# Layer 0 of a two-layer trunk: tiles of 4,4,4,4,4,3,3,3,4 blocks with alternating units

**Trace summary.** One profiled execution on the slowest core, in us unless ns is written; L12 is line 12 of the kernel. 1 busy time (PEld: TensorE's weight loads), 2 busy tenths in 40 slices (PEclk: granted clock), 3 DMA queues, 4 the chain that ended last, 5 costly groups with the idle time before them and its releaser, 6 DMA issues.

```text
span 1549.4 us, 29837 instructions; the slowest of 8 cores (1538.0 to 1549.4 us)
## 1 busy us (share of the span) xinstructions
PE 1441.2 (93%) x8424; PEld 707.3 (46%) x8424; DVE 860.1 (56%) x1597; ACT 709.7 (46%) x1398; POOL 575.9 (37%) x943
## 2 busy tenths in 40 slices
PE   3999999999999999999999799879888999999884
PEld 2444444444444444444446444434444554554442
DVE  3345455554554563563564446335746776776774
ACT  4234343342443342343333423246556677767762
POOL 2421232331331331331332322124656566566454
PEclk9999999999999999999999999998989999999987
DMA  8994315323424423332243173377787665766532
GB/s 163 174 185 88 85 45 89 103 53 78 129 30 74 130 42 69 123 49 61 82 69 123 29 129 65 127 190 140 149 178 161 187 172 158 200 165 161 157 96 82
DMA packets 158408, 177.84 MB, mean 115 GB/s; under 512 B 112312, under 2 KB 122264, under 8 KB 154536
## 3 DMA queue, kind: packets, MB, share of 16 engines
q1 hardware_dynamic: 149608, 134.12, 32.7%
q0 software_dynamic: 8208, 41.42, 17.2%
q10 hardware_dynamic: 432, 0.41, 0.1%
HBM read 122.27 MB, written 67.78 MB: 123 GB/s over the span
## 4 chain that ended last, share of the span: by engine, by line
PE 77%; DMA 5%; DVE 5%; issue 5%; ACT 4%; POOL 3%; SPq 1%; DVEq 0%; ACTq 0%; POOLq 0%
PE ps L645 40%; PE ps L725 14%; PE ps L741 12%; PE ps L823 5%; PE ps L789 3%; DMA y1s<-wpl 2%; DMA PF<-P 2%; DVE SW L1068 1%; PE ps L652 1%; ACT P L830 1%; ACT L830 1%; DMA XP<-Kc 1%; PE ps L807 1%; PE ps L809 1%; DVE SW L973 1%
## 5 line engine op out<-in xcount | busy, mean ns | idle before, releaser
L645 PE MATMUL ps<-yT,we 128*128 128x512 bf16 (+1 forms) x3456 | 694.9, 363 | 8.0 <-ACT SU L830 4.7
L645 PEld LDWEIGHTS ps<-yT,we 128*128 128x128 bf16 x3456 | 323.4, 99 | 369.8 <-issue 13.5
L741 PE MATMUL ps<-yL,w 128*128 128x512 bf16 (+1 forms) x1096 | 255.9, 386 | 1.2 <-ACT zg L830 1.2
L725 PE MATMUL ps<-wo,big 128*128 128x512 bf16 x1056 | 231.5, 380 | 3.6 <-DVE big L970 3.4
L1303 POOL TENSOR_TENSOR big<-SW,SZ 128x512 bf16<-128x512 f32 (+1 forms) x72 | 105.1, 1460 | 220.1 <-DVE SW L970 211.9
L830 ACT ACTIVATE P<-ps,nm 128x128 bf16<-128x128 f32 x512 | 145.1, 372 | 72.3 <-DVE nm L973 72.0
L970 DVE TENSOR_TENSOR h<-ps,h 128x512 f32<-128x512 f32 x130 | 89.2, 686 | 144.2 <-PE ps L725 133.3
L725 PEld LDWEIGHTS ps<-wo,big 128*128 128x128 bf16 x1056 | 103.1, 98 | 127.6 <-issue 7.8
L741 PEld LDWEIGHTS ps<-yL,w 128*128 128x128 bf16 x1096 | 105.2, 100 | 120.8 <-issue 12.6
L973 DVE SCALAR_TENSOR_TENSOR SZ<-SU,cstt,SZ 128x512 f32<-128x512 f32 (+1 forms) x144 | 101.8, 707 | 76.2 <-ACT SZ L830 65.9
L901 ACT COPY SZ<-ps 128x512 f32<-128x512 f32 (+1 forms) x72 | 39.6, 550 | 206.6 <-PE ps L645 196.5
(11 more groups left out here) (108 smaller groups left out, 1515.2 us busy)
## 6 DMA issues: line engine op xcount, KB each, us to landing
h<-x_ext SPq DMA_DIRECT2D x33, 512.0 KB, 5.7
h1d<-h SPq DMA_DIRECT2D x32, 512.0 KB, 2.9
h1d<-rowc POOLq DMA_DIRECT2D x32, 512.0 KB, 7.0
h<-h1d SPq DMA_DIRECT2D x32, 512.0 KB, 5.9
out<-h SPq DMA_DIRECT2D x32, 512.0 KB, 3.3
y1d<-y1s SPq DMA_DIRECT2D x33, 256.0 KB, 2.1
yL<-y1d SPq DMA_DIRECT2D x33, 256.0 KB, 5.0
we<-wB POOLq DMA_DIRECT2D x8, 1024.0 KB, 17.4
```

What stands on the lines that cost most here:

```text
L645: r = e.matmul(out=ps[:, b, 0:n], lhsT=wk[:, kc, :], rhs=src(kc), start=kc == 0, stop=kc == 7)
L725: r = e.matmul(out=ps[:, bk, :], lhsT=big[:, kc, 128 * st:128 * st + 128], rhs=wo[:, kc, 512 * nh:512 * nh + 512], start=o == 0, stop=o == 15)
L741: r = e.matmul(out=ps[:, b, 0:n], lhsT=wk[:, kc, :], rhs=src(kc), start=kc == 0, stop=kc == 7)
```

**Old kernel.**

| | before |
| --- | --- |
| median of 3 runs | 1555.01 us (1554.62 to 1796.36) |
| the profiled execution's own time | 1551.01 us |
| its span on the slowest core | 1549.4 us (cores 1538.0 to 1549.4) |
| TensorE busy | 1441.2 us (93%) |
| VectorE / ScalarE / GpSimd busy | 860.1 / 709.7 / 575.9 us |
| TensorE's share of the chain that ended last | 77% |
| mean granted TensorE clock, slowest core | 0.974 |

**Reference program.**

```python
def even_mixer(y, w_in, w_pool, pool_scale, conv_w, w_out):      # layer 0
    proj = y @ w_in
    u_a, gate_b, gate_c, h_c, z = jnp.split(proj, ...)
    pooled = causal_multiscale_pool(u_a.reshape(b, s, N_POOL_GROUPS, POOL_GC))
    a = jnp.einsum("bsgc,gcd->bsgd", pooled, w_pool).reshape(b, s, POOL_WIDTH) * pool_scale
    cu = gate_c * h_c
    v = conv_w[2] * cu + conv_w[1] * shift_right(cu, 1) + conv_w[0] * shift_right(cu, 2)
    bo = gate_b * v
    out = jnp.concatenate([a, bo], axis=-1) * jax.nn.silu(z)
    return out @ w_out
...
def reference(...):
    h = x
    h = h + even_mixer(rms_norm(h, norm_g[0]), ...)     # layer 0
    h = h + odd_mixer(rms_norm(h, norm_g[1]), ...)      # layer 1: sliding-window attention, gate, projection
    return rms_norm(h, final_norm_g)
```

**Modification.** The nine tiles now have 4, 4, 4, 4, 4, 3, 3, 3 and 4 blocks. In all but the first and last tile the units are taken in the order B0, A0, B1, A1, ..., B7, A7. The steps around the output projection are written for tiles of 3 and 4 blocks, so that the last two blocks of a next tile of 4 (the last one of a next tile of 3) are always transposed by DMA; only the layer-1 transposes of the tile before the last, and of the last, are on TensorE. Loads of x go by the place in the order, and the bias additions of the blocks of the tile before come at places 7 to 10 instead of units 9, 11, 13 and 15.

```diff
@@ -26,11 +26,13 @@
 HALF_PI = 1.5707963267948966
 
 
-TILE_BLOCKS = [list(range(4 * i, 4 * i + 4)) for i in range(7)] + [[28], [29, 30, 31, 32]]
+NB0 = 33
+TILE_SIZES = (4, 4, 4, 4, 4, 3, 3, 3, 4)
+TILE_BLOCKS = [list(range(sum(TILE_SIZES[:i]), sum(TILE_SIZES[:i + 1]))) for i in range(len(TILE_SIZES))]
 NT0 = len(TILE_BLOCKS)
-NB0 = 33
 UNITS = [("B", j) for j in range(8)] + [("A", c) for c in range(8)]
 KC_ORDER = list(range(8, 16)) + list(range(8))
+UNIT_ORDER = [list(range(16)) if i in (0, NT0 - 1) else [j // 2 + 8 * (j % 2) for j in range(16)] for i in range(NT0)]
 
 NT1 = 8
 NB1 = 32
@@ -116,7 +118,7 @@
     for i, blocks in enumerate(TILE_BLOCKS):
         nxt = TILE_BLOCKS[i + 1] if i + 1 < NT0 else []
         for k in range(len(UNITS)):
-            steps.append(("unit", i, k))
+            steps.append(("unit", i, UNIT_ORDER[i][k]))
             if late:
                 steps += late.pop(0)
             if k == 9:
@@ -137,32 +139,30 @@
                     steps.append(("n1y", i, blocks[st - 1]))
             steps += [("n1s", i, blocks[-1]), ("n1T", i, blocks[-2]), ("n1y", i, blocks[-1]), ("n1T", i, blocks[-1])]
             break
-        if len(blocks) != 4 or len(nxt) != 4:
-            rest_T = [("n0T", i + 1, b) for b in rest]
-            for st, b in enumerate(blocks):
-                steps.append(("op", i, b))
-                if st == 0:
-                    steps += [("n0y", i + 1, r) for r in rest]
-                if st >= 1:
-                    steps.append(("n1s", i, blocks[st - 1]))
-                if rest_T:
-                    steps.append(rest_T.pop(0))
-                if st >= 2:
-                    steps.append(("n1T", i, blocks[st - 2]))
-                if st >= 1:
-                    steps.append(("n1y", i, blocks[st - 1]))
-            steps += rest_T
-            late = [[("n1s", i, blocks[-1])] + ([("n1T", i, blocks[-2])] if len(blocks) > 1 else [])
-                    + [("n1y", i, blocks[-1])], [("n1T", i, blocks[-1])]]
+
+        last = len(blocks) - 1
+        for st, b in enumerate(blocks):
+            if st == last:
+                steps += [("n0g", i + 1, r) for r in rest]
+                if last == 3:
+                    steps.append(("n1s", i, blocks[1]))
+            steps.append(("op", i, b))
+            if st == 0:
+                for r in rest:
+                    steps += [("n0y", i + 1, r), ("n0t", i + 1, r)]
+            if st == 1:
+                steps.append(("n1s", i, blocks[0]))
+        if last == 2:
+            steps.append(("n1s", i, blocks[1]))
+
+        if i + 2 == NT0:
+
+            steps.append(("n1y", i, blocks[0]))
+            late = [[("n1T", i, blocks[0]), ("n1y", i, blocks[1])]]
+            for st in range(2, len(blocks)):
+                late += [[("n1s", i, blocks[st]), ("n1T", i, blocks[st - 1])], [("n1y", i, blocks[st])]]
+            late.append([("n1T", i, blocks[-1])])
             continue
-
-        steps.append(("op", i, blocks[0]))
-        for r in rest:
-            steps += [("n0y", i + 1, r), ("n0t", i + 1, r)]
-        steps += [("op", i, blocks[1]), ("n1s", i, blocks[0]), ("op", i, blocks[2])]
-        steps += [("n0g", i + 1, r) for r in rest]
-        steps += [("n1s", i, blocks[1]), ("op", i, blocks[3])]
-
         steps += [("n1y", i, blocks[0]), ("n1t", i, blocks[0])]
         late = [[] for _ in range(len(blocks) + 1)]
         for st, b in enumerate(blocks):
@@ -437,7 +437,7 @@
         return sig["nt%d" % yslot[who]].of(who) if who in by_dma else mm.of(("nT",) + who)
 
     def unit_no(i, k):
-        return i * len(UNITS) + k
+        return i * len(UNITS) + UNIT_ORDER[i].index(k)
 
     def unit_free(i, k):
 
@@ -445,6 +445,7 @@
         if no < 0:
             return []
         j, kk = divmod(no, len(UNITS))
+        kk = UNIT_ORDER[j][kk]
         if UNITS[kk][0] == "B":
             return [("bmul", (j, kk)), ("ctail", (j, kk))]
         return [("abig", (j, kk)), ("utail", (j, kk)), ("wtail", (j, kk))]
@@ -506,10 +507,10 @@
         e.dma_start(out=h[0:16, 7, :], in_=x_ext[0:16, :]).then_inc(*sig["xh"].inc(0))
         e.dma_start(out=pcorr[:], in_=pcorr_d).then_inc(*sig["pcd"].inc(0))
         for what, i, b in l0:
-            if what == "unit" and b in (4, 8) and i + 1 < NT0:
+            if what == "unit" and UNIT_ORDER[i].index(b) in (4, 8) and i + 1 < NT0:
                 if i == 0:
                     e.wait_ge(*mm.of(("gb", 0, b - 1)))
-                for nb in (TILE_BLOCKS[i + 1][:2] if b == 4 else TILE_BLOCKS[i + 1][2:]):
+                for nb in (TILE_BLOCKS[i + 1][:2] if UNIT_ORDER[i].index(b) == 4 else TILE_BLOCKS[i + 1][2:]):
                     load_x(nb)
             if what == "n1y" and b >= 1:
                 e.wait_ge(*sig["resid"].of((0, b, 1)))
@@ -1312,8 +1313,8 @@
                             *sig["wl6"].inc("w1"))
                     else:
                         load(b + 1, "w1", four(w1, W1_O + 4 * (b - 6)), woo[b - 6])
-            if what == "unit" and i and b in (9, 11, 13, 15):
-                for nb in TILE_BLOCKS[i - 1][(b - 9) // 2:(b - 7) // 2]:
+            if what == "unit" and i and 7 <= UNIT_ORDER[i].index(b) <= 10:
+                for nb in TILE_BLOCKS[i - 1][UNIT_ORDER[i].index(b) - 7:UNIT_ORDER[i].index(b) - 6]:
                     if 1 <= nb < LATE_BIAS:
                         add_bias(nb)
 
```

**After the run.** Run time went down by 1.0%.

The changed kernel took 1540.52 us (median of 4 runs) beside 1556.53 us before: ratio 0.9895, 95% interval 0.9868 to 0.9922. Run again later beside four other kernels it took 1543.98 us against 1558.19, ratio 0.992 (0.989 to 0.9951). So it is about 15 us faster. Some executions of every kernel fall into a slower state (here one of each, 1796.36 and 1754.82 us): the medians in this document count them, the ratios do not.

The account below looks back on a forecast made before the run. The prediction took layer 0 to be bound by TensorE, except around the one-block tile. Gains of 9, 3.6, about 2 and 2 us, about 16.5 in all, took 1555 to 1538.5; 1.5 charged for alternation gave 1540 us, range 1531 to 1550.

Parts of the forecast that it names:

- The terms for the tile of one block: Around layer 0's one-block tile: gains of 9 us idle, 3.6 us narrow matmuls, about 2 us wide matmuls at lowered clock.
- The step on the alternation: In alternating tiles: an A and a B unit give TensorE 10.5 us of matmuls; B chain and 1.2 us scan fit.
- the hole: Around the one-block tile, 830 to 880 us: 11.8 us of TensorE idle, about 3 left for the last tile, gain 9.
- narrow matmuls and low clock: One-block tile: 384 matmuls at 64 ns against 54.5, gain 3.6 us; wide matmuls at lowered clock around it, about 2 us.
- fewer transposes on TensorE: Three more blocks transposed by DMA instead of TensorE, 8 transposes each at 85 ns: gain 2 us.
- the alternation earns next to nothing: In the alternating tiles: TensorE waited little before, so reordering A and B units gains almost nothing.
- the 1.5 us charged to the alternation at the output projection: At the output projection: last B product read after about 5 us, a wait of 1.7 us in six tiles before; cost 1.5 us.
- a late last B product: At the output projection: it or single buffer sets could stall TensorE 2.5 us in each of seven tiles, 17.5 us, giving 1556.

**Why the prediction was right in its number, and which step of it failed.**

The forecast was 1540 us, and the kernel took 1540.5 us. The forecast gain was 15.0 us on a median of 1555.0 for the kernel before; measured were 16.0 us on 1556.5, and 14.2 in the second comparison. The terms for the tile of one block were right in kind. The step on the alternation failed, and the exact number is in part luck: layer 0 gained 16.6 us where 15.0 were forecast, and 1.5 us, not foreseen, went lost behind it. Where the figures below are of one core, it is core 1, if nothing else is said.

- **Main cause, as measured.** Most of the gain needs both halves of the change: new tile sizes, and the alternation of A units (pooling) and B units (convolution). With both, layer 0, from its first output projection to its last transposes, fell from 866.1 to 849.4 us. With the new tile sizes alone it was 861.4, with the alternation alone 865.8. The tile of one block left TensorE idle for 11.8 of 50 us on the slowest core, at a mean granted clock of 0.90. About 5 us of this were waits for a norm of the tile before and for the transposed blocks of the next tile, which so short a tile does not hide. About 6 us were waits for the A units: one of them, of one block, gave TensorE 0.87 us of matmuls while VectorE's chain took 1.93 us, and once VectorE waited 2.9 us for GpSimd. Tiles of 3 blocks remove all of that. But when all A units of such a tile stand together, their chain takes 2.75 us a unit against 2.61 us of matmuls; the output projection then waits for the last products (11.8 us in layer 0, changed: 5.0), and its matmuls behind these waits run at a lower granted clock (237.1 us, changed: 230.3). The alternation puts 5.2 us of B matmuls between two A units and takes away both.
- **Right in kind, too small: the hole.** The prediction put the hole at 11.8 us of idle time and expected 9 back. All of it came back: of the hole's waits, 12.0 us on core 1, none is left.
- **About right: narrow matmuls and low clock.** The prediction gave 3.6 us for the narrow matmuls of the one-block tile and 2 for wide ones at the lowered clock, 5.6 in all. The projections became 3.5 us shorter and the output projection 1.2 us: 4.7 us.
- **About right: fewer transposes on TensorE.** 2 us were forecast for three blocks that DMA transposes instead; busy time fell by 2.6 us, 24 transposes fewer. But in the timeline 8 transposes, recorded as 0.61 us, delay the next work by 0.45 us, so three blocks are worth 1.3 us.
- **Wrong: "the alternation earns next to nothing".** That holds on the old sizes (866.1 to 865.8). On the new ones it earned 11.9 us (861.35 to 849.42), 8.0 in the tiles of 3 and 3.9 in those of 4. The failed step was to read the small waits of before, 3.4 us in all at the output projection, as proof of slack, and to let the B unit and "the scan of 1.2 us" fit into TensorE's time for a pair of units (10.5 us). The chain of the A units was just inside its limit: 3.28 us a unit against TensorE's 3.49 us for four blocks. The change to 3 blocks cuts TensorE's part by a quarter, to 2.61 us, but VectorE's only to 2.75, by a sixth, because the time of an instruction falls by less than its columns and the waits between them (0.42 and 0.24 us) do not shrink. With the scaling step left out on 256 of 384 columns, which makes the chain 2.48 us, and no alternation, layer 0 fell from 861.35 to 851.24 us. The prediction never asked what the sizes would do without the alternation; that the changed kernel has both kept this out of the sum.
- **Wrong in its cause: the 1.5 us charged to the alternation at the output projection.** Outside the hole these waits did grow, from 2.3 to 5.0 us, 2.7 where 1.5 were charged. But the sizes brought them: on the old sizes the alternation took all of these waits from 3.4 to 0.3 us, on the new ones from 11.8 to 5.0. What the prediction feared, a late last B product, is seen in the first tile of 3 alone: 1.0 us for a B product and 0.6 for ScalarE.
- **Not foreseen: 1.5 us at the start of layer 1.** TensorE's first projection of layer 1 now waits 1.55 us for the transposed block to leave its bank of PSUM, the memory that TensorE writes. The banks of layer 0 go round in six by a count of uses, and the change makes three fewer uses. With the order of norms and transposes of before on the new sizes (15 uses more than changed, so 12 more than before, a multiple of six) this wait is absent. With the order and the sizes of before it is absent too. This fits; no run changed the bank alone, and the time behind layer 0 scatters too much over the cores to show 1.5 us. On core 1 the terms of layer 0 add up to 12.0 - 2.7 + 3.5 + 1.2 + 2.6 = 16.6 us, beside 16.5 measured; 16.6 - 1.5 = 15.1 us, beside 16.0 and 14.2 us measured in the two comparisons.

The figures of the A chain are read from VectorE's timeline of the kernel before, four blocks on core 1 and one block on core 0; a scan starts every 3.28 us and every 1.93 us:

```profile
679.76 1.27 DVE L1068 TENSOR_TENSOR_SCAN SW<-SU,wcar 128x512 f32<-128x512 f32 x1
681.46 0.73 DVE L973 SCALAR_TENSOR_TENSOR SW<-SW,SU 128x512 f32<-128x512 f32 x1 [0.42 <-POOL wcar L1293]
682.44 0.69 DVE L970 TENSOR_TENSOR big<-SW,SZ 128x512 bf16<-128x512 f32 x1 [0.24 <-DVE SW L973]
683.04 1.28 DVE L1068 TENSOR_TENSOR_SCAN SW<-SU,wcar 128x512 f32<-128x512 f32 x1
```

```profile
862.94 0.48 DVE L1068 TENSOR_TENSOR_SCAN SW<-SU,wcar 128x128 f32<-128x128 f32 x1 [0.16 <-DVE big L970]
864.41 0.29 DVE L970 TENSOR_TENSOR big<-SW,SZ 128x128 bf16<-128x128 f32 x1 [0.24 <-DVE SW L973]
864.87 0.48 DVE L1068 TENSOR_TENSOR_SCAN SW<-SU,wcar 128x128 f32<-128x128 f32 x1 [0.16 <-DVE big L970]
```

How VectorE's instructions scale is read from the rows: the product of two fp32 tiles (`big`, written as bf16) takes 0.29 us on 128 columns, 0.56 on 384 and 0.69 on 512. The Trainium skill, page "VectorE: DVE Perf Modes", section on the TRN2 errata, gives (N+151)/0.96 ns for an fp32 tensor_tensor add. As estimates by that formula, 128, 384 and 512 columns take 291, 557 and 691 ns, and this case's products agree.

**What to carry to other kernels.**

When a tile gets smaller, compare the chain behind each kind of unit with TensorE's time for that same unit, at the new width, and not with the average over a tile. Small waits in the profile before do not show how much slack there is (3.4 us here, with 3.28 us of chain against 3.49 of matmuls): work out both rates. If one kind of unit is over its limit and another far below, interleave them before the tile is made smaller, and judge the two steps together, as either alone may show nothing.

**What the runs showed that I had not expected.**

- A wait of 2.3 us can cost up to twice its length. With the new sizes alone, TensorE waited 1.0 and 2.3 us at an output projection, and the next 5 us were granted 0.50 of the full clock, its level of 1.2 GHz; the 81 matmuls behind took 20.32 us in place of 17.64. At the next tile, after waits of 0.7 and 2.3 us, 5 us were granted 0.66 and the matmuls took 19.33 us. On another core a wait of 2.33 us once left the clock at 1.00. Waits of 0.6, 1.0 and 1.2 us in the changed kernel left it there too. Against the changed kernel, one core had 6.8 us more of waits and 6.8 us more in slower matmuls.
- The kernel before has the same: behind its wait of 2.49 us at the end of the hole the next 64 matmuls took 13.97 us on three cores and 15.4 to 15.7 us on five.
- Layer 0 repeats to 0.2 us over the eight cores where the clock does not fall, and scatters over 2.8 us (860.03 to 862.80) where it does. The span scatters by 11 to 24 us over the cores of one profile, nearly all of it in layer 1 and, with 4 to 7 us, in the start.
- A one-column copy on GpSimd, 0.19 us long, stands between scan and scaling, and VectorE is idle for 0.42 us there in each A unit, 15% of the chain of three blocks. No run took it out.
